# Two mixers with their LayerNorm steps reordered, and ScalarE's weight rounding moved one unit ahead

## The diff under test

The LayerNorms of the mixer take the two-column form: `squares` uses the squares as stationary operand and yields the variance of a token on its partition, the root and the reciprocal are 128x2 (`root`, `inverse`), and a new step `spread` writes the reciprocal to all partitions in PSUM, from where `sgu_norm` and `conv_norm` read it. `center` reads the mean from PSUM and folds the factor into each subtraction. The offset of `sgu_norm` is added by ScalarE. `sgu_add` uses three instructions instead of six. In `walk`, `center` stands right behind `sums`; `spread` stands two steps behind `squares` in the input part and one mixdown behind it in the output part; `sgu_norm`, `sgu_turn`, `sgu_mix` and `sgu_add` come later. And ScalarE walks with a lead of 5 in the dense stages: its split of unit u+5 stands before its step of unit u. VectorE keeps 4, and in the expert stages both keep 4.

```diff
-        def walk(eng, split, do, chain=None):
+        def walk(eng, split, do, chain=None, lead=LEAD):
 
             u = n = j = m = 0
 
             def unit(kind, at, *args):
-                split(at.ahead(LEAD))
+                if at.cu >= DENSE:
+                    split(at.ahead(LEAD))
+                elif at.cu + lead < DENSE + LEAD:
+                    split(at.ahead(lead))
                 do[kind](at, *args)
...
-            for v in range(2, LEAD):
+            for v in range(2, lead):
...
                 do["sums"](ln, 2 * l + 1, vv)
+                do["center"](ln, 2 * l + 1, vv)
                 one("pool", l, 1)
-                do["center"](ln, 2 * l + 1, vv)
                 one("cgate", l, 0)
-                do["squares"](ln, 2 * l + 1, vv)
-                do["sgu_norm"](l)
+                do["squares"](ln, 2 * l + 1)
                 one("cval", l, 0)
                 glu_done = n
                 do["pool_mix"](l)
                 one("cgate", l, 1)
+                do["spread"](ln, 2 * l + 1)
                 do["conv"](glu_done, l, 0)
-                do["sgu_turn"](l)
                 one("cval", l, 1)
                 glu_done = n
+                do["sgu_norm"](l)
+                one("cgate", l, 2)
+                do["sgu_turn"](l)
+                do["conv"](glu_done, l, 1)
                 do["sgu_mix"](l)
-                one("cgate", l, 2)
-                do["conv"](glu_done, l, 1)
-                do["sgu_add"](l)
                 one("cval", l, 2)
                 do["conv"](n, l, 2)
+                do["sgu_add"](l)
                 do["conv_last"](l)
...
                         do["sums"](ln, 2 * l + 2, cv)
+                        do["center"](ln, 2 * l + 2, cv)
                         n += 1
                     if k == 1:
-                        do["center"](ln, 2 * l + 2, cv)
-                        do["squares"](ln, 2 * l + 2, cv)
-                        do["conv_norm"](l)
+                        do["squares"](ln, 2 * l + 2)
+                    if k == 2:
+                        do["spread"](ln, 2 * l + 2)
+                        do["conv_norm"](ln, l)
...
-            def squares(at, count, src):
+            def squares(at, count):
                 pe.wait_ge(s["csq_ready"], count)
                 for b in range(CB):
-                    last = mm(layer_bank(at, count)[:, 1, :], cols("ones"), sq3[:, b, :], start=b == 0, stop=b == CB - 1)
+                    for c in range(2):
+                        w = slice(HALF * c, HALF * c + HALF)
+                        last = mm(layer_bank(at, count)[:, 1, w], sq3[:, b, w], cols("ones"),
+                                  start=b == 0 and c == 0, stop=b == CB - 1, skip_group_check=True)
                 last.then_inc(s["cssq_ready"], 1)
+
+            def spread(at, count):
+                pe.wait_ge(s["cinv_ready"], count)
+                for c in range(2):
+                    last = mm(layer_bank(at, count)[:, 0, HALF * c:HALF * c + HALF],
+                              inverse[:, c:c + 1].to_broadcast([P, P]), cols("ident"), start=True, stop=True)
+                last.then_inc(s["cscale_ready"], 1)
...
-            def squares(at, count, src):
+            def squares(at, count):
                 act.wait_ge(s["cssq_ready"], count)
-                A(row1, layer_bank(at, count)[:, 1, :], ACT.Sqrt, scale=1.0 / (CB * P), bias=epsilon(EPS2)).then_inc(s["croot_ready"], 1)
+                A(root[:, :], layer_bank(at, count)[:, 1, 0:T:HALF], ACT.Sqrt, scale=1.0 / (CB * P),
+                  bias=epsilon(EPS2)).then_inc(s["croot_ready"], 1)
+
+            def sgu_norm(l):
+                for b in range(CB):
+                    act.wait_ge(s["vg_ready"], CB * l + b + 1)
+                    last = A(vv[:, b, :], vv[:, b, :], ACT.Identity, bias=col(f"slb{l}", b))
+                last.then_inc(s["vn_ready"], 1)
...
-            walk(act, split, {
+            walk(act, split, lead=LEAD + 1, do={
...
             def center(at, count, src):
                 dve.wait_ge(s["sum_ready"], count)
-                ch.link(TS(nmean, layer_bank(at, count)[:, 0, :], -1.0 / (CB * P), None, MUL))
                 for b in range(CB):
-                    TT(src[:, b, :], src[:, b, :], nmean, ADD).then_inc(s["cen_ready"], 1)
-
-            def squares(at, count, src):
+                    STT(src[:, b, :], layer_bank(at, count)[:, 0, :], -1.0 / (CB * P), src[:, b, :],
+                        MUL, ADD).then_inc(s["cen_ready"], 1)
+
+            def squares(at, count):
                 dve.wait_ge(s["croot_ready"], count)
-                if count % 2:
-                    ch.link(nc.vector.reciprocal(rstd, row1))
-                else:
-                    nc.vector.reciprocal(rstd, row1).then_inc(s["psum_free"], 1)
-                    dve.wait_ge(s["psum_free"], at.n + 1)
+                nc.vector.reciprocal(inverse[:, :], root[:, :]).then_inc(s["cinv_ready"], 1)
 
             def sgu_norm(l):
+                dve.wait_ge(s["cscale_ready"], 2 * l + 1)
                 for b in range(CB):
-                    last = STT(vv[:, b, :], vv[:, b, :], col(f"slg{l}", b), rstd[:, :], MUL, MUL)
-                ch.link(last)
-                for b in range(CB):
-                    last = TS(vv[:, b, :], vv[:, b, :], col(f"slb{l}", b), None, ADD)
-                last.then_inc(s["vn_ready"], 1)
+                    STT(vv[:, b, :], vv[:, b, :], col(f"slg{l}", b), bank[1][:, 0, :],
+                        MUL, MUL).then_inc(s["vg_ready"], 1)
...
-                    for c in range(2):
-                        w = slice(HALF * c, HALF * c + HALF)
-                        ins = TT(gated[:, o, w], mixed[:, w], col(f"sgub{l}", P * o, P), ADD)
+                    both = (a.rearrange("p (c t) -> p c t", c=2) for a in (gated[:, o, :], mixed))
+                    each = col(f"sgub{l}", P * o, P).rearrange("p (c t) -> p c t", c=1).to_broadcast([P, 2, P])
+                    ins = TT(*both, each, ADD)
...
-            def conv_norm(l):
+            def conv_norm(at, l):
+                dve.wait_ge(s["cscale_ready"], 2 * l + 2)
                 for b in range(CB):
-                    STT(cv[:, b, :], cv[:, b, :], col(f"clg{l}", b), rstd[:, :], MUL, MUL).then_inc(s["cn_ready"], 1)
+                    STT(cv[:, b, :], cv[:, b, :], col(f"clg{l}", b), at.bank[:, 0, :],
+                        MUL, MUL).then_inc(s["cn_ready"], 1)
+                nc.vector.memset(token[:, 0:1], 0.0).then_inc(s["psum_free"], 1)
                 for b in range(CB):
```

More of the change, by code:

```diff
@@ L118, in build @@
         itab = sb("itab", [P, 16], mybir.dt.int32)
-        rows = sb("rows", [P, 2, T])
         root = sb("root", [P, 2])
         inverse = sb("inverse", [P, 2])
-        row1, rstd = rows[:, 0, :], rows[:, 1, :]
         token = sb("token", [P, 2])
@@ L179, in build @@
         vtok = work[:, 0:3, :].rearrange("p a t -> p (a t)").rearrange("p (c x) -> p c x", c=2)
-        gated, sq3, sgate, nmean, vv = (work[:, 3:6, :], work[:, 6:9, :], work[:, 9:11, :],
-                                        work[:, 11, :], work[:, 12:15, :])
+        gated, sq3, sgate, vv = work[:, 3:6, :], work[:, 6:9, :], work[:, 9:11, :], work[:, 12:15, :]
         s = {}
@@ L189, in build @@
                 shortc_ready scq_ready mhi_ready mlo_ready zs_ready ysq_ready gssq_ready groot_ready gy_ready
-                gate_ready sum_ready cen_ready csq_ready cssq_ready croot_ready cn_ready
-                cs_ready vn_ready vtp_ready vtok_ready smix_ready diff_ready diag_ready taps_ready taps_added pool_ready poolv_ready
+                gate_ready sum_ready cen_ready csq_ready cssq_ready croot_ready cinv_ready cscale_ready cn_ready
+                cs_ready vg_ready vn_ready vtp_ready vtok_ready smix_ready diff_ready diag_ready taps_ready taps_added pool_ready poolv_ready
                 logit_ready rsub_ready rexp_ready sel_ready count_ready tab_ready xt_ready xth_ready
@@ L891, in _ @@
                 "sgu_norm": nothing, "sgu_turn": sgu_turn, "sgu_mix": sgu_mix, "pool": up, "su": up,
-                "center": nothing, "pool_mix": pool_mix, "sgu_add": nothing, "conv_norm": nothing, "conv": conv, "conv_last": nothing, "route": route, "modulate": nothing, "place": nothing, "gather": gather,
+                "spread": spread, "center": nothing, "pool_mix": pool_mix, "sgu_add": nothing, "conv_norm": nothing, "conv": conv, "conv_last": nothing, "route": route, "modulate": nothing, "place": nothing, "gather": gather,
                 "turn_place": turn_place, "turn_copy": nothing, "gathered": gathered, "combine": nothing, "e_gate": e_gate, "e_up": e_up, "banks_free": banks_free,
@@ L1154, in _ @@
                 "d_gate": d_gate, "d_up": nothing, "d_hid": d_hid, "down": nothing, "sv": sv, "cgate": cgate, "cval": nothing,
-                "sums": nothing, "squares": squares, "sgu_norm": nothing, "sgu_turn": sgu_turn,
```

(3 more changed lines are left out.)

## The program it belongs to

```python
def second_block(x, c, ...):
    for l in range(DEPTH):
        h = rms_norm_2(x, mix_norm_g[l]) * (1.0 + scale_m) + shift_m
        p_pool, p_conv, p_sgu = jnp.split(h @ w_in[l], ...)
        out_a = multiscale_pool(p_pool, pool_w[l], pool_scale[l])
        out_b = conformer_conv(p_conv, conv_w[l], conv_b[l], conv_ln_g[l], conv_ln_b[l])
        out_c = spatial_gating(p_sgu, sgu_ln_g[l], sgu_ln_b[l], sgu_w[l], sgu_b[l])
        x = x + gate_m * (jnp.concatenate([out_a, out_b, out_c], axis=-1) @ w_out[l])
        ...

def layer_norm(x, g, b):
    mu = jnp.mean(xf, axis=-1, keepdims=True)
    var = jnp.mean(jnp.square(xf - mu), axis=-1, keepdims=True)
    return (xf - mu) * lax.rsqrt(var + EPS) * g + b

def conformer_conv(p, conv_w, conv_b, ln_g, ln_b):
    glu = val * jax.nn.sigmoid(gate)
    y = 31-tap depthwise convolution of glu + conv_b
    return jax.nn.silu(layer_norm(y, ln_g, ln_b))

def spatial_gating(p, ln_g, ln_b, sgu_w, sgu_b):
    v = layer_norm(v, ln_g, ln_b)
    return u * (sgu_w mixes v over the positions of a 128-chunk, per head, + sgu_b)
```

## Where the time went without the edit

| | |
|---|---|
| median of three runs | 2338.17 us |
| profiled execution | 2339.0 us, its span 2337.3 us |
| TensorE busy | 2260.4 us, 97% |
| VectorE busy | 1923.4 us, 82% |
| ScalarE busy | 1494.8 us, 64% |
| mean granted TensorE clock | 0.984 |
| read from HBM | 601 MB, 258 GB/s over the span |

### Its profile

One profiled execution on the slowest core, in us unless ns is written; L12 is line 12 of the kernel. 1 busy time (PEld: TensorE's weight loads), 2 busy tenths in 40 slices (PEclk: granted clock), 3 DMA queues, 4 the chain that ended last, 5 costly groups with the idle time before them and its releaser, 6 DMA issues.

```text
span 2337.3 us, 42489 instructions
## 1 busy us (share of the span) xinstructions
PE 2260.4 (97%) x14630; PEld 2058.7 (88%) x14630; DVE 1923.4 (82%) x2725; ACT 1494.8 (64%) x2041; POOL 51.5 (2%) x101
## 2 busy tenths in 40 slices
PE   9999999998999998999999799999999999999998
PEld 8889999997999997999988688888888888888886
DVE  6676799767769987877678598989898999999896
ACT  6666555666555556454454387777877777777775
POOL 0000010000001100011000000000000000000000
PEclk9999999999999999999999799999999999999999
DMA  6334687433457852368642299998989898989894
GB/s 249 135 127 172 224 297 283 157 145 127 145 187 292 300 216 103 117 252 306 243 144 91 117 365 353 354 371 339 377 331 379 330 389 328 381 327 381 336 374 181
DMA packets 90511, 603.31 MB, mean 258 GB/s; under 512 B 10048, under 2 KB 10176, under 8 KB 23616
## 3 DMA queue, kind: packets, MB, share of 16 engines
q1 hardware_dynamic: 76464, 551.37, 62.2%
q0 software_dynamic: 13968, 50.86, 6.4%
HBM read 601.14 MB, written 1.05 MB: 258 GB/s over the span
## 4 chain that ended last, share of the span: by engine, by line
PE 86%; DVE 7%; ACT 5%; issue 2%; DVEq 0%; ACTq 0%
PE bank L811 13%; PE bank L813 13%; PE bank L812 13%; PE bank L563 13%; PE bank L564 12%; PE bank L565 12%; DVE area L1450 2%; ACT whi L908 2%; DVE wlo L1191 2%; PE bank L631 2%; PE bank L820 1%; ACT work L974 1%; PE bank L859 1%; PE bank L577 1%; ACT work L983 1%
## 5 line engine op out<-in xcount | busy, mean ns | idle before, releaser
L1191 DVE TENSOR_TENSOR wlo<-raw,whi 128x1024 fp32r<-128x1024 f32 x706 | 841.5, 1221 | 175.4 <-ACT whi L908 174.0
L908 ACT CAST whi<-raw 128x1024 fp32r<-128x1024 f32 x706 | 729.3, 1050 | 85.1 <-PE bank L813 61.8
L563 PE MATMUL bank<-nhi,whi 128*128 128x256 f32 x1936 | 558.7, 289 | 0.0
L564 PE MATMUL bank<-nhi,wlo 128*128 128x256 f32 x1936 | 552.7, 285 | 0.0
L565 PE MATMUL bank<-nlo,whi 128*128 128x256 f32 x1936 | 552.4, 285 | 0.0
L811 PE MATMUL bank<-whi,mhi 128*128 128x512 f32 x1344 | 530.1, 394 | 2.4 <-DVE mlo L1605 1.4
L813 PE MATMUL bank<-whi,mlo 128*128 128x512 f32 x1344 | 524.5, 390 | 0.0
L812 PE MATMUL bank<-wlo,mhi 128*128 128x512 f32 x1344 | 523.6, 390 | 0.0
L1191 DVE TENSOR_TENSOR wlo<-area,whi 128x1024 fp32r<-128x1024 f32 x336 | 391.0, 1219 | 3.6 <-ACT whi L908 3.6
L563 PEld LDWEIGHTS bank<-nhi,whi 128*128 128x128 f32 x1936 | 376.4, 194 | 7.2 <-issue 6.1
L564 PEld LDWEIGHTS bank<-nhi,wlo 128*128 128x128 f32 x1936 | 376.6, 195 | 0.4
(11 more groups left out here) (271 smaller groups left out, 1990.6 us busy)
## 6 DMA issues: line engine op xcount, KB each, us to landing
raw<-weights SPq DMA_DIRECT2D x353, 1024.0 KB, 5.8
area<-weights SPq DMA_DIRECT2D x168, 1024.0 KB, 7.1
area<-ada POOLq DMA_DIRECT2D x96, 512.0 KB, 4.5
par<-params SPq DMA_DIRECT2D x1, 2690.0 KB, 17.7
h<-x_t SPq DMA_DIRECT2D x4, 256.0 KB, 4.5
out_t<-area SPq DMA_DIRECT2D x4, 256.0 KB, 2.3
cond<-cond_rows POOLq DMA_DIRECT2D x1, 512.0 KB, 4.6
par<-params SPq DMA_DIRECT2D x1, 169.0 KB, 3.5
```

The lines of the kernel that those rows point to most:

```text
L563: mm(out, whi[:, slot, w], xh, start=start, stop=False, skip_group_check=True)
L564: mm(out, wlo[:, slot, w], xh, start=False, stop=False, skip_group_check=True)
L908: copy(whi[:, at.slot, :], src).then_inc(s["hi_ready"], 1)
L1191: TT(wlo[:, at.slot, :], at.source()[0], whi[:, at.slot, :].bitcast(F32), SUB).then_inc(s["lo_ready"], 1)
```

## Timing with the edit

New time over old: 0.9839, so faster.

The changed kernel takes 2299.95 us (median of 4 runs, 2298.61 to 2303.28) against 2338.22 us: a ratio of 0.9839, 95% interval 0.9823 to 0.9854, or 38 us less. The forecast was 2302.5 us. The profiled execution is the slowest of the four (span 2301.6 us, own time 2303.28), so 35.7 us are to be found in its trace. Lines have moved: L698 is now L701, L1332 is L1352, L738 is L743, L770 is L783, L908 is L921, L1191 is L1211.

The account below looks back on a forecast made before the run. TensorE was taken to bound the kernel, with 29.7 us of its waits reachable. 15 + 12.6 + 11.35 - 3.2 = 35.75 us off the profiled 2339.0 gave 2303.2, stated as 2302.5 us for the median; range 2295.5 to 2322.

Parts of the forecast that it names:

- The clock term: Six half-clock stretches at stalls in state-space stages and mixers go with those stalls, returning 11.35 us (0 to 11.35).
- What bounds the kernel: TensorE, busy 97% of the span; the change can reach 29.7 us of its waits in state-space stages and mixers.
- State-space waits: TensorE's transposes and product there wait 15.9 us; ScalarE casting one unit further ahead returns 15 (0 to 15.9).
- VectorE's waits for the cast: State-space stage: sign of being right, VectorE's waits for ScalarE's weight cast fall from 25.1 us to a few.
- The extra cast at the start: ScalarE, ahead of the first unit's bias step: one more cast, about 1.0 us, hidden and costed at nothing.
- Mixer waits: TensorE waits 13.8 us in two mixers for squares and convolutions; earlier centering and reordering return 12.6 (0 to 13.8).
- Added work: Mixer norms on TensorE: more calls for squares plus the spread, 0.8 us four times, 3.2 us (2 to 4).
- rival A: Stalls go but slow clock stays, drops falling elsewhere: 2302.5 + 9 to 11 = 2313 us; chance 0.13.
- B: State-space stage: ScalarE's lead gives nothing, another link of the ping-pong being as long: 2325 us; chance 0.11 shared with E.
- E: ScalarE's new slot wait holds the cast no earlier than before; only the mixer gains, as in B; shared chance 0.11.
- C: Mixer order gives a third only, VectorE's 13.1 us against 12.7 leaving no room: 2312 us; chance 0.08.
- D: Feed-forward stages: weights needed one unit earlier land late, stalling ScalarE, then TensorE: slower, 2352 us; chance 0.04.

Follow-up runs that it names:

- e1: The kernel before with only ScalarE's lead raised to 5 in the dense stages, without the mixer changes: 2315.75 us.
- e5: The changed kernel with ScalarE's lead of 5 ending at unit 48, the last before the first layer's output projection, then 4: 2316.7 us.
- e3: The changed kernel with VectorE's lead raised to 5 as well, so both engines run at 5: 2333.2 us.
- e4: The changed kernel with ScalarE's lead at 4 and VectorE's at 3 in the dense stages, keeping the offset of one: 2298.1 us.
- e7: The changed kernel with the sgu addition moved back ahead of the third convolution's gate product on VectorE: 2300.55 us.
- e9: The changed kernel's order with the old full-width norm: ones matrix as stationary operand, 256-column root and reciprocal, no spread: 2302.0 us.
- e2: The changed kernel with ScalarE's lead back at 4, leaving the mixer order and two-column norms alone: 2329.9 us.
- e6: The changed kernel with the sgu norm's centering moved back behind the second pooling unit: 2307.2 us.
- e11: The changed kernel itself, unaltered, run and profiled again on the same chip beside two other versions: 2300.8 us.
- e10: The changed kernel with leads 4 (ScalarE) and 3 (VectorE), old wide norm, sgu transposes behind the second convolution, sgu product behind the last gate-product unit: 2300.9 us.

## Afterwards

### Why the prediction was right

The time lay 2.6 us under the forecast, and each step can be held against the profile. The mechanism of the waits was right. The clock term was not, and the total came out so close because other errors made up for it.

**What bounds the kernel:** right. The 29.7 us of waits were what the change could reach; 28.1 are gone.

**State-space waits,** taken as 15 of 15.9: all 15.9 went. The first head pair, for which I kept 0.9 us, has no wait either. e1 and e5 show that the lead is the cause, e3 and e4 that the offset between the two engines is what counts in it. The loops that I worked out hold: VectorE's took 10.6 us in the step with the masks (10.4 worked out as a mean of steps with and without them), ScalarE's from the relus at 99.46 to the product at 107.07 7.6 us (7.3), TensorE's step 11.3 us (22.56 for two, from the transposes at 99.52 to those at 122.08), as worked out, and L1352 was done 2.3 us early and more (3 worked out). One sign was wrong: VectorE's waits for the cast did not shrink to "a few" but to 9.5 us, one in most steps. They cost nothing because VectorE's loop is shorter than TensorE's. The extra cast at the start, priced at nothing, cost nothing: from the first norm's spread to the first product it is 4.3 us before and after.

**Mixer waits,** taken as 12.6 of 13.8: 12.2 went. The third convolutions kept 1.6 us in two mixers (1.2 worked out). Right in size, wrong in two reasons: that the sgu addition's place matters (e7: it doesn't) and that the short reciprocal takes part in the gain (e9: no more than the spread costs). The order does most of it (e2: 11.2 of the mixers' 14.0 us), and centering before the second pooling unit is half of it (e6: 7.4 us).

**Added work,** taken as 3.2 us: the squares took 1.26 us to the next start, the sums of the old width take 1.11; the spread took 0.44, not 0.71. That is 0.6 us each time, 2.4 in all. The term was priced with the length of a row, which runs on beside what follows: the spread's row (L750) is 0.60 us long, and the next product starts after 0.44.

**The clock,** taken as 11.35 us: this term failed as a mechanism; by size about three quarters of it came. In the profiled execution half clock fell from 71.7 to 54.6 us ahead of the last norm; TensorE is busy for 60.2 us of the first and 43.9 us of the second, so by the forecast's own reckoning 8.2 us came back. All six stretches at the stalls are gone, but others stand behind norms, at 864.20 for one, where before none stood: rival A in part. In e1 the four stretches left the heads and the total stayed at 71.7 us. And e6 shows a stall of 2.36 us without half clock behind it. The trace of before had such a stall too, which the forecast passed over: the transposes at 139.88 had waited 1.71 us, as much as those ahead of the stretches at 165.77 and 575.37, and the clock stayed full. The Trainium skill (TensorE: Matmul & The Clock Gate, Part 1) says that the activity count runs freely. The two profiles of the changed kernel agree in that their stretches lie in different places: the second (e11) has one at 31.90 and none at 242.98 and 454.60, and 58.0 us in all against 54.6.

**Sum after the fact,** for the profiled execution: 15.9 + 12.2 + 8.2 - 2.4 = 33.9 of 35.7 us. The remaining 1.8 us are perhaps starts behind a stall that are late as well, which the waits' list leaves out and which I had put into the low end only; no run isolates them. They seem to lie in the mixers, which gain 14.0 us, where waits, added work and one stretch less at half clock make 11.5 (12.2 - 2.4 + 1.7). That this sum was forecast as 35.75 is luck: the clock was 3.2 us too high, the mixer's waits 0.4, and the state-space waits (0.9), the added work (0.8) and these 1.8 us made up for it. The median of the runs gains 2.6 us more than the profiled execution; the two profiles of this code differ by 1.9 us in block one alone, so I leave that unassigned.

**Rivals:** B and E fell with e1, C with the mixers' 14 us, D with the harmless waits for weights, 6.1 and 12.7 us in the two profiles of the changed kernel. For work on a product's output the Trainium skill (VectorE: DVE Perf Modes, Rules for kernel authors) offers a copy from PSUM first where many operations follow. Here the three reads did not call for it: three centering steps that read PSUM took 1.08 us, against 1.10 for the additions from SBUF and 0.42 for the copy in front of them (L1418).

### What to carry to other kernels

Where two engines hand a tile to each other inside an in-order step, let the producer run one step further ahead than the consumer: here the offset removed the wait of the engine that bounds the time, and more depth for both did not. A rest of the consumer's wait (9.5 us here) does no harm as long as its loop stays shorter than that engine's. Read a wait's releaser back through the idle time of the engine that released it; here the list named VectorE, and the cause was ScalarE's cast, for which VectorE had waited four instructions earlier. Move a norm's reduction ahead of the next long item in the slow engine's queue before shortening its operations, and book a gain in clock with both ends.

### What was not expected

TensorE's half clock did not follow the stalls as closely as the trace of before suggested: the four state-space stretches went with the stalls in the runs that removed them in both layers, but in e1 the total stayed as it was, a 2.36 us stall in a mixer (e6) had none behind it, and with the same code its total moved by 3.4 us from one execution to the next. And ScalarE's waiting for weights differed between two profiles of the same code, 6.1 and 12.7 us, and reached 22.7 us in e10, without any effect on the time that could be measured.
